# Prompt attention on halves of the array: two kv heads on the rows, query halves on the columns, masks as products, four head groups written out

### What is the reference?

```python
def _masked_softmax(s, mask):
    s = jnp.where(mask, s.astype(jnp.float32), NEG_INF)
    m = jnp.max(s, axis=-1, keepdims=True)
    p = jnp.where(mask, jnp.exp(s - m), 0.0)
    return p / jnp.maximum(jnp.sum(p, axis=-1, keepdims=True), 1e-30)
...
def _win_prompt(q, k, v):
...
    rel = qpos[:, :, None] - kpos[:, None, :]
    mask = (rel >= 0) & (rel < WINDOW) & (kpos[:, None, :] >= 0)
    qg = q.reshape(B, nb, WIN_QBLOCK, NSA_KV_HEADS, Q_PER_KV, HEAD_DIM)
    s = jnp.einsum('bnqhgd,bnkhd->bnqhgk', qg, kband) * SCALE
    prob = _masked_softmax(s, mask[None, :, :, None, None, :])
    o = jnp.einsum('bnqhgk,bnkhd->bnqhgd', prob.astype(vband.dtype), vband)
    return o.reshape(B, T, NSA_HEADS, HEAD_DIM)
...
def _layer(x, pos, p, past):
...
    o_cmp, p_grp = _cmp_attention(q, kc_all, vc_all, pos, p)
    o_slc = _slc_attention(q, ks_all, vs_all, pos, p_grp)
    g = jax.nn.sigmoid(g_nsa.reshape(B, T, NSA_HEADS, 3))
    o = g[..., 0:1] * o_cmp + g[..., 1:2] * o_slc + g[..., 2:3] * o_win
...
```

### What was edited?

Units are now pairs of both kv heads: (head group j, query tile i, branch), each pair with one score plan, and the four head groups are written out as one sequence of 192 units. Scores take K=64 rows of each kv head, the two heads alternating between the row halves, in two banks for a pair of up to four tiles and in all four banks for a wider one. Masks are added in PSUM by products of an identity with the mask (two K=64 parts, fp32r), so tiles on the edge are pieces of their own. Transposes are split by the row half of the probabilities into two banks of 64 columns each; ScalarE copies one half of every unit and VectorE the other; the value products are split by column half. The outputs of a head group are transposed in the course of the next one. GpSimd no longer builds `qz`. The added lines, cut; the lines that they replace stand in the listing above:

```diff
+    pairs = [(j, i, br, [0] if br == CMP else list(range(0 if br == SLC else max(0, i - WT), i + 1)))
+             for j in range(NG) for i in range(TT) for br in (CMP, SLC, WIND)]
+    slot, last, free, starts = 0, [None] * 4, [], [[] for _ in range(2 * len(pairs) + 1)]
+    at = []
+    for v, (_, _, _, tiles) in enumerate(pairs):
+        wide = len(tiles) > 4
+        banks = (range(0, 4) if wide else range(2 * slot, 2 * slot + 2))
+        at.append((0, 2) if wide else (2 * slot, 2 * slot + 1))
+        free.append(max((last[k] for k in banks if last[k] is not None), default=None))
+        for k in banks:
+            last[k] = 2 * v + 1
+        slot = 0 if wide else 1 - slot
+    return pairs, at, free
+def prompt_starts(free, ahead):
+    starts, v = [[] for _ in range(2 * len(free) + 1)], 0
+    for u in range(-1, 2 * len(free)):
+        while v < len(free) and v <= u // 2 + ahead and (free[v] is None or free[v] <= u):
+            starts[u + 1].append(v)
             v += 1
+    assert v == len(free)
+    return starts
...
+    pairs, s_at, s_free = prompt_units()
+    starts = prompt_starts(s_free, 2)
+    U, UT, PROBS = 2 * len(pairs), 6, 6
...
+        masks_f = sb("masks_f", [P, 2, 3 * P + TT * DH])
+        masks = sb("masks", [P, 2, 3 * P + TT * DH], F32R)
...
+        s_ps = pb("s", [P, 4 * 512])
+        pt_ps = [pb(f"pt{k}", [P, TT, DH]) for k in range(2)]
+        o_ps = [pb(f"o{k}", [P, NKV, 3, DH]) for k in range(2)]
...
+        def unit(u):
+            return pairs[u // 2] + (u % 2,)
+        def scores_of(u):
+            _, _, br, tiles, g = unit(u)
+            at = 512 * s_at[u // 2][g]
+            return s_ps[:, at:at + (NC_P if br == CMP else len(tiles) * P)]
+        keys_in = lambda br: NC_P if br == CMP else P
+        turn = lambda u: u // (U // NG)
+        finishes = lambda u: u % (U // NG) == 4 and turn(u) > 0
         @block.sync
         def _(sp):
+            sp.dma_start(masks_f[:], d["prompt_masks"]).then_inc(m_ld, 16)
+            sp.dma_start(any_cmp[:], d["any_cmp"]).then_inc(m_ld, 16)
             sp.dma_start(r["hT"][:, :, 0:TOK], d["hT_kept"]).then_inc(h_ld, 16)
             sp.wait_ge(h_ld, 16)
...
+            def score(v):
+                j, i, br, tiles = pairs[v]
+                if s_free[v] is not None:
+                    pe.wait_ge(exp_done, s_free[v] + 1)
+                n, k0 = len(tiles) * P, tiles[0] * P
+                queries = [qkT[half(g), j, i * P:(i + 1) * P] for g in range(NKV)]
+                if br == CMP:
+                    for k in range(2):
+                        for g in range(NKV):
+                            at = 512 * s_at[v][g]
+                            pe.matmul(s_ps[:, at:at + DH], masks[half(g), k, 0:P], masks[half(g), k, 3 * P + i * DH:3 * P + (i + 1) * DH],
+                                      start=(k == 0), stop=False)
+                    for g in range(NKV):
+                        ins = pe.matmul(scores_of(2 * v + g), queries[g], kc_p[half(g), :], start=False, stop=True)
                     ins.then_inc(s_done, 1)
+                    return
+                edges = {n - P: P, **({0: 2 * P} if br == WIND and i >= WT else {})}
+                at = 0
+                while at < n:
+                    w = P if at in edges else min(512 - at % 512, n - P - at)
+                    for g in range(NKV):
+                        ins = pe.matmul(scores_of(2 * v + g)[:, at:at + w], queries[g], qkT[half(g), NG + br - 1, k0 + at:k0 + at + w],
+                                        start=True, stop=at not in edges)
+                    for k in range(2 if at in edges else 0):
+                        for g in range(NKV):
+                            col = edges[at]
+                            ins = pe.matmul(scores_of(2 * v + g)[:, at:at + P], masks[half(g), k, 0:P], masks[half(g), k, col:col + P],
+                                            start=False, stop=(k == 1))
+                    at += w
+                ins.then_inc(s_done, 1)
+            def transpose(u):
+                _, _, br, tiles, _ = unit(u)
+                pe.wait_ge(exp_done, u + 1)
+                if u:
+                    for k in range(2):
+                        pe.wait_ge(pt_set[k], u)
+                if u and finishes(u - 1):
+                    for k in range(2):
+                        pe.wait_ge(oT_set[k], turn(u))
+                n = keys_in(br)
+                for m in range(len(tiles)):
+                    for k in range(2):
+                        ins = pe.transpose(pt_ps[k][0:n, m, :], prob[u % PROBS][half(k), m * P:m * P + n], ident[half(k), half(k)])
+                ins.then_inc(pt_done, 1)
+            def features(j, u):
+                pe.wait_ge(oj_set, TT * j + TT)
+                for k in range(2):
+                    pe.wait_ge(pt_set[k], u + 1)
+                for i in range(TT):
+                    for k in range(2):
+                        ins = pe.transpose(pt_ps[k][:, i, :], o_j[j % 2][half(k), i, :], ident[half(k), half(k)])
+                ins.then_inc(oT_done, 1)
+            def values(u):
+                _, i, br, tiles, g = unit(u)
+                for k in range(2):
+                    pe.wait_ge(pt_set[k], u + 1)
+                if u % UT == 0 and u // UT > 1:
+                    pe.wait_ge(o_taken, u // UT - 1)
+                n = keys_in(br)
+                for m, t in enumerate(tiles):
+                    v = vc_p[:, half(g)] if br == CMP else v_nat[:, t, br, half(g)]
+                    for k in range(2):
+                        ins = pe.matmul(o_ps[i % 2][half(k), g, br, :], pT[u % 2][0:n, m, half(k)], v,
+                                        start=(m == 0), stop=(m == len(tiles) - 1))
+                ins.then_inc(pv_done, 1)
+            pe.wait_ge(masks_set, 1)
+            for v in starts[0]:
+                score(v)
+            for u in range(U):
+                transpose(u)
+                for v in starts[u + 1]:
                     score(v)
+                if u:
+                    values(u - 1)
+                if finishes(u):
+                    features(turn(u) - 1, u)
+            values(U - 1)
+            features(NG - 1, U - 1)
+        def take(eng, copy, u, k):
+            _, _, br, tiles, _ = unit(u)
+            eng.wait_ge(pt_done, u + 1)
+            if u > 1:
+                eng.wait_ge(pv_done, u - 1)
+            n = keys_in(br)
+            copy(pT[u % 2][0:n, 0:len(tiles), half(k)], pt_ps[k][0:n, 0:len(tiles), :]).then_inc(pt_set[k], 1)
+        def take_features(eng, copy, j, k):
+            eng.wait_ge(oT_done, j + 1)
+            at = oT[:, j, 0:SEQ].rearrange("p (i q) -> p i q", q=P)[:, :, half(k)]
+            copy(at, pt_ps[k][:]).then_inc(oT_set[k], 1)
         @block.scalar
         def _(act):
             copy = lambda out, in_: act.activation(out, in_, ACT.Copy)
+            act.wait_ge(m_ld, 32)
+            copy(masks[:], masks_f[:]).then_inc(masks_set, 1)
+            def exponentials(u):
+                s = scores_of(u)
+                act.wait_ge(max_set, u + 1)
+                if u >= PROBS:
+                    act.wait_ge(pt_done, u - PROBS + 1)
+                act.activation(prob[u % PROBS][:, 0:s.shape[1]], s, ACT.Exp, bias=nmax[:, u:u + 1],
+                               accum_out=sums[:, u:u + 1]).then_inc(exp_done, 1)
+            for v in starts[0]:
+                for g in range(NKV):
+                    exponentials(2 * v + g)
+            for u in range(U):
+                take(act, copy, u, 0)
+                for v in starts[u + 1]:
+                    for g in range(NKV):
+                        exponentials(2 * v + g)
+                if finishes(u):
+                    take_features(act, copy, turn(u) - 1, 0)
+            take_features(act, copy, NG - 1, 0)
         @block.vector
         def _(dve):
             link = Chain(dve, ch_v)
             copy = dve.tensor_copy
+            dve.wait_ge(m_ld, 32)
+            def maximum(u):
+                dve.wait_ge(s_done, u // 2 + 1)
+                dve.tensor_reduce(nmax[:, u:u + 1], scores_of(u), X, ALU.max, negate=True).then_inc(max_set, 1)
...
+            def output(j, i):
+                n = TT * j + i
+                dve.wait_ge(pv_done, UT * n + UT)
+                link(dve.tensor_tensor(parts[:], o_ps[i % 2][:], coef[:].unsqueeze(3).to_broadcast([P, NKV, 3, DH]), ALU.mult))
+                dve.sem_inc(o_taken, 1)
+                if i == 0 and j > 1:
+                    dve.wait_ge(oT_done, j - 1)
+                at = o_j[j % 2][:, i, :].rearrange("p (g c) -> p g c", g=NKV)
+                link(dve.tensor_tensor(at, parts[:, :, 0, :], parts[:, :, 1, :], ALU.add))
+                link(dve.tensor_tensor(at, at, parts[:, :, 2, :], ALU.add))
+                dve.sem_inc(oj_set, 1)
+            for v in starts[0]:
+                for g in range(NKV):
+                    maximum(2 * v + g)
+            for u in range(U):
```

(71 more changed lines are left out.)

76 lines of the change are left out of this document (11 added, 65 removed).

### Where does the old version spend its time?

One profiled execution on the slowest core, in us unless ns is written; L12 is line 12 of the kernel. 1 busy time (PEld: TensorE's weight loads), 2 busy tenths in 40 slices (PEclk: granted clock), 3 DMA queues, 4 the chain that ended last, 5 costly groups with the idle time before them and its releaser, 6 DMA issues. The chain is left out here.

```text
span 2730.1 us, 45106 instructions
## 1 busy us (share of the span) xinstructions
PE 2442.8 (89%) x17738; PEld 2044.3 (75%) x17738; DVE 1150.0 (42%) x2109; ACT 783.1 (29%) x1499; POOL 178.4 (7%) x249
## 2 busy tenths in 40 slices
PE   4994976999967779999969999897999998999998
PEld 2552766999944457777747888643999998999998
DVE  1552872555444456766723111022222122555554
ACT  1211142444333334434412011011211112444442
POOL 0000231111022100000000000010000000000000
PEclk9997986999869979979989999999999998999999
DMA  5005301333144520000011111221211112112122
GB/s 197 20 0 157 63 2 66 129 141 132 48 168 179 209 76 1 1 1 0 0 46 40 47 25 45 77 77 58 72 38 46 46 39 87 47 39 73 46 72 73
DMA packets 133719, 183.11 MB, mean 67 GB/s; under 512 B 21952, under 2 KB 111744, under 8 KB 125088
## 3 DMA queue, kind: packets, MB, share of 16 engines
q1 hardware_dynamic: 114624, 91.09, 11.6%
q0 software_dynamic: 13664, 85.46, 8.4%
q10 hardware_dynamic: 5312, 4.96, 0.5%
HBM read 162.46 MB, written 23.16 MB: 68 GB/s over the span
## 5 line engine op out<-in xcount | busy, mean ns | idle before, releaser
L2881 DVE TENSOR_TENSOR f_a_lo<-aT,f_a_hi 128x1088 fp32r<-128x1088 f32 x128 | 164.5, 1290 | 122.9 <-ACT f_a_hi L2843 122.6
L1318 PE MATMUL c_h_ps<-c_xT_hi,c_w_hi 64*128 64x256 f32 (+1 forms) x1152 | 199.0, 312 | 0.9 <-ACT c_xb L1445 0.6
L2820 PE MATMUL f_ps<-f_a_hi,f_w_hi 128*128 128x384 f32 (+1 forms) x768 | 174.0, 335 | 18.9 <-DVE f_a_lo L2881 11.7
L1318 PE MATMUL c_h_ps<-c_xT_lo,c_w_hi 64*128 64x256 f32 (+1 forms) x1152 | 187.7, 292 | 0.0
L1318 PE MATMUL c_h_ps<-c_xT_hi,c_w_lo 64*128 64x256 f32 (+1 forms) x1152 | 187.6, 291 | 0.0
L2843 ACT ACTIVATE f_a_hi<-aT 128x1088 fp32r<-128x1088 f32 x128 | 141.3, 1109 | 144.5 <-PE f_ps L2820 144.4
L2667 PE MATMUL e_ps<-e_h_hi,e_w_hi 128*128 128x384 f32 (+1 forms) x768 | 170.2, 330 | 11.4 <-DVE e_h_lo L2714 11.4
L2820 PE MATMUL f_ps<-f_a_lo,f_w_hi 128*128 128x384 f32 (+1 forms) x768 | 171.9, 332 | 0.0
L2820 PE MATMUL f_ps<-f_a_hi,f_w_lo 128*128 128x384 f32 (+1 forms) x768 | 171.4, 331 | 0.0
L2667 PE MATMUL e_ps<-e_h_hi,e_w_lo 128*128 128x384 f32 (+1 forms) x768 | 169.8, 329 | 0.0
L2667 PE MATMUL e_ps<-e_h_lo,e_w_hi 128*128 128x384 f32 (+1 forms) x768 | 169.7, 329 | 0.0
(11 more groups left out here) (449 smaller groups left out, 4734.8 us busy)
## 6 DMA issues: line engine op xcount, KB each, us to landing
aT<-in_w_ffn SPq DMA_DIRECT2D x32, 512.0 KB, 4.1
f_w<-in_w_ffn SPq DMA_DIRECT2D x32, 512.0 KB, 3.4
m_w_g<-in_w_in SPq DMA_DIRECT2D x16, 512.0 KB, 5.1
w_qkv<-in_w_in SPq DMA_DIRECT2D x8, 652.0 KB, 16.9
scratch_x<-o_x POOLq DMA_DIRECT2D x9, 512.0 KB, 4.8
hT<-scratch_x POOLq DMA_DIRECT2D x4, 1152.0 KB, 7.0
scratch_hT_kept<-hT SPq DMA_DIRECT2D x1, 4352.0 KB, 19.2
hT<-scratch_hT_kept SPq DMA_DIRECT2D x1, 4352.0 KB, 13.6
```

What stands on the lines that cost most here:

```text
L1318: ins = pe.matmul(h_ps[:, h, 0:n], w1_parts[wp][rows, v, 2 * c + l + CS * half, :], xT[c % RING][xp][rows, l * n + half:l * n + half + n], ...
L2820: ins = pe.matmul(ps[f][:, b, 0:cols], w[m % 2][wp][:, k, f * P:(f + 1) * P], a[n % AB][ap][:, at:at + cols], start=(n == 0 and e == 0), s ...
L2881: dve.tensor_tensor(a_lo[n % AB][:], aT[:, KC * c + k, :], a_hi[n % AB][:].bitcast(F32), ALU.subtract).then_inc(a_split, 1)
```

### What were the times without the change?

| | |
|---|---|
| median of three runs | 2729.82 us |
| profiled execution | 2731.69 us, span 2730.1 us |
| TensorE busy over the span (matmul, weight load) | 2442.8 us, 2044.3 us |
| VectorE, ScalarE, GpSimd busy over the span | 1150.0 us, 783.1 us, 178.4 us |
| prompt attention, first score to last copy | 991.4 to 1383 us |
| mean granted clock of TensorE | 0.927 of full speed |

### What was predicted before the run?

The prediction took TensorE to bound the prompt attention. About 95 to 100 us saved there, less 55 us of standing in wide query tiles, left about 42 us: 2688 us, range 2645 to 2732, faster with chance 0.80.

### Faster or slower?

Slower: a run takes 2.4% more time than it did.

The kernel became slower: 2792.71 us (median, 2785.26 to 2796.9) against 2726.58 us for the kernel before in the same comparison, a ratio of 1.0242 with a 95% interval from 1.0214 to 1.0270. The forecast was 2688 us, faster. The profiled execution has a span of 2788.8 us, where the one of before has 2730.1 us.

What follows compares the result with a forecast made beforehand.

Steps and rivals of the forecast that it cites:

- TensorE sets the time of the stage: Prompt attention before the change: TensorE busy 377 of 392 us at clock 0.91, VectorE 262 us, ScalarE 170 us.
- TensorE's work falls by 95 to 100 us: Prompt attention: savings on scores, values (35 us), transposes (5 to 10 us) and head-group gaps sum to about 95 to 100 us.
- The narrow half carries the gain: Prompt attention: narrow half and joints between head groups carry the gain, about 42 us left; the wide half gains little.
- the joints between head groups: Gaps between head groups, 2 to 3 us each plus the refill: some 10 us saved.
- Wide pairs lose their lead, worth 55 us: Wide pairs take all four banks, so TensorE stands 3 to 4 us per 16 wide query tiles: 55 us given back.
- the rival: New standstills keep the clock at 0.5 over a third of wide stages, costing 60 us or more: 2755 us; slower 0.13.
- the sum: TensorE savings in the prompt attention of about 95 to 100 us, less 55 us of standing, leaving about 42 us.
- the case of a fall: Clock at 0.5 over a third of the wide stages, costing 60 us or more: 2755 us; slower 0.13.

### Why was the prediction wrong?

- **The cause of the slowdown.** The prompt attention went from 392 to 445 us because TensorE came to stand for 101 us of it instead of 15, and its granted clock fell from 0.91 to 0.75. The standing comes from how the two heads of a pair and the buffers are tied together: 40 us are waits of transposes for exponentials, all in the wide query tiles, and 55 us waits for copies of transposed probabilities, most of them in the narrow ones. With the ties cut in three places (the scores' lead kept over wide pairs, the second head's maximum and exponential put behind the next copy, whole-tile transposes on alternating buffers), with the smaller score, mask and value products still in place, the standing is 27 us, the clock 0.87 and the kernel 2715.61 us, a ratio of 0.9953 [0.9936, 0.9970] to the one before, where the change as made has 1.0242. The transposes are the old ones there, so that run also goes without what the split ones saved. A wide unit's scores share one bank in it, so it is a measurement of the schedule and not a usable kernel.
- **TensorE sets the time of the stage: right before, and only half right after.** It was busy for 377 of 392 us. After the change it is busy for 344 of 445, and no engine is full.
- **TensorE's work falls by 95 to 100 us: near.** Busy time times clock, an estimate, fell from 343 to 258 us, by 85. Row and column halves do overlap: with only the values put on column halves in the kernel before, they took 92.9 us instead of 140.5, and score products of 512 columns on row halves, with a mean duration of 623 ns, kept TensorE busy for 273 ns each (17.5 us for 64) where those over all rows took 505 ns. The Trainium skill says in "TensorEngine Tiling (Array Packing)", section "Performance Considerations", that tiling speeds up TensorE but not the reading out of PSUM, which may become the bottleneck after a fourfold speedup. Here TensorE did come to wait for the reading out of PSUM, 55 us, but not for its throughput: the two copying engines were busy for only 216 and 176 us of 445.
- **The narrow half carries the gain: wrong, and the largest miss.** The prediction gave the gain to the narrow query tiles (units of up to four key tiles) and the joints between head groups, and put no standing there. They went from 144 to 186 us, 42 of the 53 us lost; the wide tiles went from 248 to 259. The narrow tiles stand 43 us instead of 2, all of it for copies, and their clock fell from 0.81 to 0.64. With transposes and copies as before the change their standing is 8 us.
- **Wide pairs lose their lead, worth 55 us: a real part, but not the whole.** The prediction had TensorE stand 3 to 4 us per wide query tile, because a wide pair holds all four banks of scores. The trace has 40 us of waits of transposes for exponentials, but also 55 us of waits for copies that the prediction did not have. Each unit's transposes go through two buffers that VectorE and ScalarE must both empty, and those copies stand in the engines' order behind the maxima of both heads (2.36 us in the widest tiles), their exponentials (2.2 us) and, once for each query tile, the weighting of its outputs. Keeping the lead alone gave 2798.2 us, nothing gained: the waits moved to the copies, 109 us. Putting the second head's maximum and exponential behind the next copy as well took them to 71 us and the kernel to 2747.6 us. Undoing the transposes and copies alone gave 2762.14 us and left 4 us of waits for copies and 43 us for exponentials. With the copies cut to their first tile the kernel took 2774.94 us and the waits for copies were still 48 us, so their length is little of it.
- **The clock was priced in the rival, not in the sum: the step that turned the sign.** The work saved (85 us) and the standing added (86 us) cancel; the clock is what is left. The prediction had no term for it in the sum and gave the case of a fall, 2755 us with the clock at 0.5 over a third of the wide stages, little weight. The clock fell to 0.75 over the whole stage. TensorE's busy time less busy time times clock, an estimate of the cost, is 86 us instead of 34, and it fell further in the narrow tiles, to 0.64, than in the wide ones, to 0.82. Products that nobody reads, put where TensorE stands in the wide tiles, brought the clock there to 1.00 and their time from 259 to 231 us; the narrow tiles did not change. The stage took 418 us instead of 445, and the kernel 2753.22 us, ratio 1.0084 [1.0048, 1.0120], with more work. The Trainium skill says in "TensorE: Matmul & The Clock Gate", section "HAM oscillation — how this bites in real kernels", of a kernel whose TensorE waits long enough for transfers between bursts of products, that each burst starts again at the lower clock. The trace agrees in part: here the gaps are waits for other engines of at most 2.4 us, and the clock is lower where they are and 1.00 where they are filled, but with all three ties cut the narrow tiles stood for only 5 of 156 us and still had a clock of 0.73.
- **A saving on TensorE was taken as time.** In the schedule of before, values on column halves took 23 us off TensorE's busy time and 9 us off the stage, 2723.92 us, ratio 0.9969 [0.9944, 0.9994]. The rest became standing for which the profile shows no wait (17 us, 10 of them in two gaps of 5 us between head groups), and the run also had an empty instruction ahead of each unit's values, so it does not show whether the saving would have been kept without it. How the 53 us split among the three ties was not taken apart either; they overlap, since taking one away moved the wait to the next.

### What carries over to other kernels?

When a change makes the products cheaper by handling two heads at once, list for each engine what stands ahead of the short copies that the next products need: a block of two maxima and two exponentials holds them back for as long as both take, whatever the share of busy time says. Count the buffers per unit after the change as well as the banks, because giving the scores their lead alone changed nothing here. Check the part of the stage that is to carry the gain as closely as the part that is feared for: here the narrow units, with short copies and no missing bank, lost 42 of the 53 us. And price a gap on TensorE twice, once as time standing and once as the clock at which the work behind it runs: here the standing grew by 86 us and the clock cost 52 us more.

### What did the runs show of the hardware?

- Added work can pay by the granted clock: 352 records of filling, all in the wide query tiles, raised it there from 0.82 to 1.00 and took 28 us off them, and the stage went from 445 to 418 us.
- Little standing did not bring a high clock: with all three ties cut the narrow tiles stood for 5 of 156 us at a clock of 0.73, where in the kernel before they stood for 2 of 144 us at 0.81.
- The same 2320 records were busy for 377 us at a clock of 0.91 and for 508 us at 0.72, when only the number of score banks, the buffers of probabilities and the lead of the units differed; the kernel took 2986.02 us with less of them.
- Value products with 64 stationary columns on alternating column halves took 92.9 us for 2112 records, 44 ns each, where full-width ones took 140.5 us for 1056, 133 ns each.
